# A two-layer decoder trunk: stacked filter taps, a bias as a row of the inverse transform, and vector and scalar work in another order

## What was changed

The taps come from the host as three stacked copies of 31 taps and a zero row (96 rows). One copy is multiplied high by high, one low by high and one high by low, so that a single matmul in the rounded type takes the place of a float32 one; ScalarE and VectorE form the high and low parts first. The taps' products move from blocks 4 to 7 to blocks 5 to 8, and their load moves behind that of block 4. The convolution's bias becomes one more row of the product that goes into the inverse transform, loaded by a small transfer; ScalarE then copies the inverse's result out, and VectorE only measures it. The casts of the first blocks come ahead of the squares of x and of two of the groups of x. Fewer dummy products keep the clock at the start, and those ahead of the layer norm are spread over its wait. In the value stage the eviction of a turn comes within that turn, the attention outputs of both heads come together, the splits of the heads are placed elsewhere, and the first block of the output product waits for fewer heads. At the end, the last block finishes one row group before the other, each row group is squared and scaled by itself, and the stores come in another order.

```diff
         out[:, h, 0:m] = forward[part, 0:block].T
         out[0:m, 2 + h, :] = inverse[part, 0:block]
         out[0:m, 4 + h, 0:taps - 1] = inverse[part, block:n]
-        out[0:taps, 6 + h, 0:m] = kernel[part, taps - 1 - np.arange(taps)].T
+        for copy in range(3):
+            out[32 * copy:32 * copy + taps, 6 + h, 0:m] = kernel[part, taps - 1 - np.arange(taps)].T
+    out[m, 2, :] = 1.0
     return out.astype(np.float32)
...
           attn_subln_g, attn_w_o, ffn_w_gate, ffn_w_up, ffn_dw, ffn_dw_b, ffn_w_down, rope_rows, dft_rows, out):
     _, T, D = x_in.shape
     F = ffn_w_gate.shape[2]
-    TAPS = conv_dw.shape[1]
+    STACK = conv_dw.shape[0]
+    TAPS = STACK // 3 - 1
     FTAPS = ffn_dw.shape[1]
     KD, KF, TB = D // P, F // P, T // P
     FPAD = FTAPS - 1
     HALF = (3 * (P + TAPS - 1) // 2 - 1) // 2
...
         dft_in = sb("dft_in", [P, 8, P], stack=start_mem)
-        rows_t = sb("rows_t", [TAPS, D], stack=start_mem)
+        rows_t = sb("rows_t", [STACK, D], stack=start_mem)
+        kern_op = sb("kern_op", [STACK, 2, P], F32R, stack=start_mem)
+        sb("before_conv", [P, 2 * TB * 2 * WIDE + TB * 2 * WIDE + 2 * 2 * WIDE + 2 * D + 2 * 6 * P
+                           - 8 * P - D - 2 * P], stack=start_mem)
+        taps_op = sb("taps_op", [STACK, D], F32R, stack=start_mem)
         start_mem.close()
         attn_mem = ExitStack()
...
                 cols = slice(WIDE * c, WIDE * (c + 1))
-                for n, v in enumerate((conv_b_in[0:1, D:2 * D], conv_b_in[0:1, 0:D], conv_dw_b[0:1, :])):
+                for n, v in enumerate((conv_b_in[0:1, D:2 * D], conv_b_in[0:1, 0:D])):
                     sp.dma_start(in_rows[:, c % 2, n, :], v[:, cols].to_broadcast([P, WIDE])
                                  ).then_inc(in_rows_loaded, 16)
+
+            def load_dw_bias(c):
+
+                if c == 0:
+                    sp.wait_ge(prod_cleared, 1)
+                else:
+                    sp.wait_ge(prod_split, 4 * c)
+                for b in range(TB):
+                    sp.dma_start(prod[HALF:ROWS, 2 * b, :], conv_dw_b[0:1, WIDE * c:WIDE * (c + 1)]
+                                 ).then_inc(dw_bias_loaded, 16)
             width = D // X_PARTS
...
-            sp.dma_start(rows_t[:, :], conv_dw[0]).then_inc(taps_loaded, 16)
+            conv_in_block(STAGES)
             sp.dma_start(dft_in[:, :, :], dft_rows).then_inc(dft_loaded, 16)
+            sp.dma_start(rows_t[:, :], conv_dw).then_inc(taps_loaded, 16)
             load_in_rows(0)
-            for at in range(STAGES, 2 * STAGES):
+            for at in range(STAGES + 1, 2 * STAGES):
                 conv_in_block(at)
             load_in_rows(1)
...
                 conv_in_block(at)
+                if at in (10, 17, 25):
+                    load_dw_bias((at - 9) // 8)
                 if at in (19, 27):
                     c = 2 + (at - 19) // 8
-                    sp.wait_ge(conv_kept, TB * (c - 1))
+                    sp.wait_ge(evacuated, BANKS + 4 * (c - 1))
                     load_in_rows(c)
...
-            for scaled_rows, cols in ((tail_scaled, slice(D - WIDE, D)), (row_scaled, slice(0, D - WIDE))):
-                for b in range(TB):
-                    sp.wait_ge(scaled_rows[b], 1)
-                    sp.dma_start(out_v[b][:, cols], resid[:, b, cols]).then_inc(stored, 16)
+            for b, scaled_rows, cols in ((0, tail_scaled, slice(D - WIDE, D)), (0, row_scaled, slice(0, D - WIDE)),
+                                         (1, row_scaled, slice(0, D - WIDE)), (1, tail_scaled, slice(D - WIDE, D))):
+                sp.wait_ge(scaled_rows[b], 1)
+                sp.dma_start(out_v[b][:, cols], resid[:, b, cols]).then_inc(stored, 16)
             sp.wait_ge(stored, 16 * 2 * TB)
...
                     act.wait_ge(prod_ready, 4 * c + 2 * b + m + 1)
-                    nc.scalar.activation(prod_op[0:HALF, b, m, 0, :], prod[0:HALF, 2 * b + m, :], ACT.Copy).then_inc(prod_high, 1)
+                    if b == 0 and m == 0:
+                        act.wait_ge(dw_bias_loaded, 16 * TB * (c + 1))
+                    nc.scalar.activation(prod_op[0:ROWS, b, m, 0, :], prod[0:ROWS, 2 * b + m, :], ACT.Copy).then_inc(prod_high, 1)
+
+            def keep_conv(c, b, banks):
+
+                act.wait_ge(inverse_done, TB * c + b + 1)
+                if (c, b) == (CH - 1, TB - 1):
+                    act.wait_ge(conv_measured, TB * CH)
+                nc.scalar.activation(conv[:, b, WIDE * c:WIDE * (c + 1)], banks[:, b, :], ACT.Copy).then_inc(conv_kept, 1)
+
+            def taps_hi():
+
+                act.wait_ge(taps_loaded, 16)
+                act.wait_ge(dft_loaded, 16)
+                nc.scalar.activation(kern_op[:, :, :], dft_in[0:STACK, 6:8, :], ACT.Copy).then_inc(taps_high, 1)
+                nc.scalar.activation(taps_op[:, :], rows_t[:, :], ACT.Copy).then_inc(taps_high, 1)
             def keep_taps(n):
...
             warm_up(ACT.Square)
+            x_hi(0)
             hi(0, (0, 0), 0)
-            x_hi(0)
             hi(0, (0, 0), 1)
             hi(0, (0, 1), 0)
+            hi(0, (0, 1), 1)
             x_hi(1)
-            hi(0, (0, 1), 1)
             for at in range(len(ORDER["conv_in"]) - 1):
                 c, j = divmod(at, 8)
                 hi(0, (0, at + 2), 0)
-                if at < 2:
-                    x_hi(at + 2)
-                if at < X_PARTS:
-                    x_squares(at)
+                if at in (2, 3):
+                    x_squares(2 * (at - 2))
+                    x_squares(2 * (at - 2) + 1)
                 if at == X_PARTS:
+                    taps_hi()
                     rms_root(STAT["input"])
                 if j == 4:
                     open_gate(c)
-                if 4 <= at < 8:
-                    keep_taps(2 * (at - 4))
-                    keep_taps(2 * (at - 4) + 1)
+                if 5 <= at < 9:
+                    keep_taps(2 * (at - 5))
+                    keep_taps(2 * (at - 5) + 1)
+                if 0 < c < CH - 1 and j == 6:
...
                 if c > 0 and j in (3, 4):
                     prod_hi(c - 1, j - 3)
                 hi(0, (0, at + 2), 1)
+                if at < 2:
+                    x_hi(at + 2)
                 if at == 6:
                     act.wait_ge(lam_summed, 1)
                     nc.scalar.activation(lam_exp[:, 0:2], lam_sum[:, 0:2], ACT.Exp).then_inc(lam_exped, 1)
                     nc.scalar.activation(sin_t[:, :], sin_t[:, :], ACT.Sin, scale=rope_c[:, 1:2]).then_inc(angle_acted, 1)
             last = CH - 1
             glu_hi(last)
+            for b in range(TB):
+                keep_conv(last - 1, b, acc)
             prod_hi(last, 0)
             prod_hi(last, 1)
+            keep_conv(last, 0, aux)
             hi(0, (0, B["conv_out"] + 1), 0)
             warm_up(ACT.Sqrt)
-            hi(0, (0, B["conv_out"] + 1), 1)
             for b in range(TB):
                 act.wait_ge(ln_ready, b + 1)
                 nc.scalar.activation(ln_root[:, b:b + 1], ln_mean[:, b, 1:2], ACT.Sqrt,
                                      bias=const[:, 1:2]).then_inc(ln_rooted, 1)
+            keep_conv(last, 1, aux)
             warm_up(ACT.Silu, 1)
...
             norm_quarter(0)
+            hi(0, (0, B["conv_out"] + 1), 1)
             def norm_hi(n, c, gain):
...
                         warm_up(ACT.Sqrt)
-                squares(n, CH - 1, C[name])
                 if gain is not None:
+                    squares(n, CH - 1, C[name])
                     norm_hi(n, CH - 1, gain)
-                rms_root(n)
+                    rms_root(n)
             def hidden_high(i, name, e):
...
+                    if j == 3 and not first:
+                        heads_hi(i - 1, 1)
                     hi(0, (0, B["v"] + 4 * i + j + 2), 1)
                     if first and j == 1:
                         exps(HEADS)
                         keep_probs(HEADS)
                     elif j == 0 and not first:
                         squares_of(i - 1, 0)
+                        squares_of(i - 1, 1)
                     elif j == 1 and not first:
                         root_of(i - 1, 0)
-                        squares_of(i - 1, 1)
+                        root_of(i - 1, 1)
                     elif j == 2 and not first:
-                        root_of(i - 1, 1)
                         heads_hi(i - 1, 0)
-                    elif j == 3 and not first:
-                        heads_hi(i - 1, 1)
             v_turn(0, True)
...
-            act.wait_ge(rms_ready, len(STAT))
-            act.wait_ge(gained, TB * (CH - 1))
-            rows = resid[:, 0, 0:D - WIDE]
-            nc.scalar.activation(rows, rows, ACT.Copy, scale=row_scale[:, STAT["down1"], 0:1]).then_inc(row_scaled[0], 1)
+            n = STAT["down1"]
+            for b in range(TB):
+                act.wait_ge(evacuated, BANKS + C["down1"] + TB * (CH - 1) + b + 1)
+                act.wait_ge(squared, TB * (CH * n + CH - 1) + b)
```

(193 more changed lines are left out.)

13 lines of the change are left out of this document (8 added, 5 removed).

## The computation

```python
def reference(x, ...):                      # x (1, 256, 2048) float32, two layers
    for i in range(2):
        h = rms_norm(x, norm_mix[i])
        mix = conformer_conv(h, ...) if i == 0 else diff_attention(h, positions, ...)
        x = x + mix
        h = rms_norm(x, norm_ffn[i])
        x = x + conv_ffn(h, ...)            # (silu(causal_dwconv(h @ w_gate, 3 taps)) * (h @ w_up)) @ w_down, width 5504
    return rms_norm(x, norm_final)

def conformer_conv(x, w_in, b_in, dw, dw_b, ln_g, ln_b, w_out, b_out):
    a, gate = split(x @ w_in + b_in, 2)     # 2048 -> 4096
    h = a * sigmoid(gate)
    h = causal_dwconv(h, dw, dw_b)          # 31 taps for each channel, plus a bias
    h = silu(layer_norm(h, ln_g, ln_b))
    return h @ w_out + b_out

def diff_attention(x, ...):                 # 8 heads, each with two score maps of 128 and values of 256
    q, k, v = split(x @ w_qkv, ...); q, k = partial_rope(q), partial_rope(k)
    a = softmax(q1 k1) - lam * softmax(q2 k2)              # causal
    return (rms_norm(a @ v, subln_g) * (1 - lam_init)) @ w_o
```

## The kernel as it stood

| what | value |
| --- | --- |
| time, median of 3 (lowest to highest) | 2175.28 us (2174.7 to 2177.27) |
| the profiled execution's own time | 2175.13 us |
| its span | 2173.3 us |
| PE busy | 2144.0 us, 99% of the span |
| PEld, DVE, ACT busy | 84%, 67%, 48% |
| bytes moved, mean rate | 399.57 MB, 184 GB/s |
| rate in the stretches 16 to 30, 30 to 40 and 40 to 76 us | 286, 257 and 203 GB/s |
| share of time in which the DMA engines were busy, same stretches | 0.87, 0.79, 0.61 |
| PE busy in 220 to 242 us, with its granted clock | 17.75 of 22.00 us, 0.88 |
| PE busy in 1265 to 1356 us, with its granted clock | 82.18 of 91.00 us, 0.98 |
| chain that ended last | PE 96%; DVE, DMA, SPq and ACT 1% each |

### Profiler output for the unedited kernel

One profiled execution on the slowest core, in us unless ns is written; L12 is line 12 of the kernel. 1 busy time (PEld: TensorE's weight loads), 2 busy tenths in 40 slices (PEclk: granted clock), 3 DMA queues, 4 the chain that ended last, 5 costly groups with the idle time before them and its releaser, 6 DMA issues.

```text
span 2173.3 us, 30564 instructions
## 1 busy us (share of the span) xinstructions
PE 2144.0 (99%) x11078; PEld 1822.1 (84%) x11078; DVE 1449.7 (67%) x2131; ACT 1044.7 (48%) x1479; POOL 40.1 (2%) x50
## 2 busy tenths in 40 slices
PE   8999999999999999999999999999999999999998
PEld 7788788888888888888888877888888888888886
DVE  5556767777777774544688866667777777764543
ACT  6444555544454444444554443554544454444443
POOL 7000000000000000000000000000000000000000
PEclk9999999999999999999999999999999999999999
DMA  7555356666666665555655544466666666656553
GB/s 246 196 188 189 129 181 177 191 193 185 185 190 193 184 187 199 184 192 189 187 168 174 185 162 155 155 188 183 190 192 184 185 192 193 183 194 217 189 190 110
DMA packets 513852, 399.57 MB, mean 184 GB/s; under 512 B 6535, under 2 KB 425313, under 8 KB 513505
## 3 DMA queue, kind: packets, MB, share of 16 engines
q1 hardware_dynamic: 513600, 398.67, 59.1%
q10 hardware_dynamic: 192, 0.07, 0.0%
HBM read 396.61 MB, written 2.10 MB: 183 GB/s over the span
## 4 chain that ended last, share of the span: by engine, by line
PE 96%; DVE 1%; DMA 1%; SPq 1%; ACT 1%; issue 0%; DVEq 0%; ACTq 0%
PE acc L1352 35%; PE acc L1357 17%; PE acc L1383 12%; PE acc L1384 12%; PE acc L1385 12%; PE acc L1610 1%; PE acc L1612 1%; PE acc L1611 1%; DMA sb_stage<-in_conv_w_in 1%; PE aux L1399 0%; PE aux L1621 0%; PE aux L1448 0%; PE aux L1569 0%; ACT sb_w_hi L519 0%; DVE sb_w_lo L820 0%; PE aux L1466 0%
## 5 line engine op out<-in xcount | busy, mean ns | idle before, releaser
L820 DVE TENSOR_TENSOR sb_w_lo<-sb_stage,sb_w_hi 128x1024 fp32r<-128x1024 f32 x744 | 907.2, 1222 | 532.8 <-ACT sb_w_hi L519 529.2
L519 ACT ACTIVATE sb_w_hi<-sb_stage 128x1024 fp32r<-128x1024 f32 x744 | 781.8, 1053 | 679.4 <-PE acc L1385 392.7
L1352 PE MATMUL acc<-sb_normed,sb_w_hi 128*128 128x512 f32 x3264 | 1027.4, 396 | 0.0
L1357 PEld LDWEIGHTS acc<-sb_normed,sb_w_lo 128*128 128x128 f32 x3264 | 613.1, 188 | 144.9
L1357 PE MATMUL acc<-sb_normed,sb_w_lo 128*128 128x256 f32 x3264 | 641.4, 278 | 0.0
L1352 PEld LDWEIGHTS acc<-sb_normed,sb_w_hi 128*128 128x128 f32 x3264 | 497.7, 189 | 0.6
L1383 PE MATMUL acc<-sb_w_hi,sb_hidden 128*128 128x512 f32 x688 | 267.9, 389 | 0.0
L1385 PE MATMUL acc<-sb_w_hi,sb_hidden 128*128 128x512 f32 x688 | 267.7, 389 | 0.0
L1384 PE MATMUL acc<-sb_w_lo,sb_hidden 128*128 128x512 f32 x688 | 267.7, 389 | 0.0
L525 ACT ACTIVATE sb_corr<-acc 128x256 f32<-128x256 f32 x204 | 76.9, 377 | 210.5 <-PE acc L1357 210.4
L1385 PEld LDWEIGHTS acc<-sb_w_hi,sb_hidden 128*128 128x128 f32 x688 | 129.1, 188 | 27.0
(11 more groups left out here) (185 smaller groups left out, 1612.7 us busy)
## 6 DMA issues: line engine op xcount, KB each, us to landing
sb_stage<-in_ffn_w_gate SPq DMA_DIRECT2D x86, 1024.0 KB, 5.4
sb_stage<-in_ffn_w_up SPq DMA_DIRECT2D x86, 1024.0 KB, 5.4
sb_stage<-in_ffn_w_down SPq DMA_DIRECT2D x80, 1024.0 KB, 4.9
sb_stage<-in_attn_w_qkv SPq DMA_DIRECT2D x48, 1024.0 KB, 5.3
sb_stage<-in_conv_w_in SPq DMA_DIRECT2D x31, 1024.0 KB, 6.4
sb_stage<-in_conv_w_out SPq DMA_DIRECT2D x16, 1024.0 KB, 4.9
sb_stage<-in_attn_w_o SPq DMA_DIRECT2D x16, 1024.0 KB, 4.9
sb_stage<-in_ffn_w_down SPq DMA_DIRECT2D x8, 768.0 KB, 4.3
```

Of the source, the lines that this page charges most:

```text
L519: nc.scalar.activation(w_hi[:, (2 * first + h) % PIECES, 0:size], stage[:, first % STAGES, off:off + size], ACT.Copy).then_inc(hi_ready, 1)
L820: nc.vector.tensor_tensor(w_lo[:, slot, 0:size], stage[:, first % STAGES, off:off + size], w_hi[:, slot, 0:size].bitcast(F32), ALU.subtrac ...
L1352: nc.tensor.matmul(acc[:, bank, :], w_hi[:, slot, q * P:(q + 1) * P], operand[:, k, :], start=begin, stop=False, skip_group_check=True)
L1357: return nc.tensor.matmul(acc[:, bank, T:2 * T], w_lo[:, slot, q * P:(q + 1) * P], operand[:, k, 0:T], start=False, stop=end, skip_group_c ...
```

## Forecast, written ahead of the run

TensorE, busy for 99% of the span, was taken to bound the kernel. Terms of 5.5 + 10 + 2 + 4 + 2.5 = 24 us gave 2151.5 us, with a range of 2146 to 2160 us.

## On the chip

New time over old: 0.9867, so faster.

| | before | changed |
| --- | --- | --- |
| time, median (lowest to highest) | 2176.28 us (2174.7 to 2178.61, 4 runs) | 2147.74 us (2146.68 to 2148.17, 4 runs) |
| ratio, 95% interval | | 0.9867 (0.985 to 0.9884) |
| span of the profiled execution | 2173.3 us | 2144.9 us |

A forecast was written before the change was run, and what follows sets the result against it.

The forecast's parts named there:

- What bounds the kernel: TensorE, busy for 99% of the span; only its work or waits count; weight stream bounds nothing after 40 us.
- The taps' products: In four blocks, float32 products of about 1.9 us become two rounded products of 0.23 us: 5.5 us saved.
- The value stage: Three TensorE waits of 3.2, 1.5 and 4.1 us go, plus 1.5 us of half clock: 10 us together.
- The start: Three waits for weights, 2.4 us, shrink by block 4 loaded before the taps and casts ahead of squares: 2 us.
- The convolution's end: Ahead of the layer norm VectorE loses a 1.12 us cast and four 0.6 us additions; ScalarE returns part: 4 us.
- The kernel's end: Serial chain from last eviction to last scaling; one row group goes ahead and the last store is smaller: 2.5 us.
- The way to a slower kernel: Larger taps and casts make weights of blocks 5 to 9 late; 25 us or more lost, 2178 us; chance 0.01.

The follow-up runs named there:

- wo_wait_back: The changed kernel with only the first block's wait of the attention's output product put back (twelve heads' tiles instead of eight): 2154.57 us.
- v_only: The kernel before with only the value stage's part of the change: 2165.35 us against 2175.85 us, ratio 0.9949.

## Review

### Why the prediction came out right in its total, and where it missed

The main cause of the 28.5 us is that waits and products were taken out of TensorE's own sequence, which is busy for 99% of the span. The largest part, 11.6 us, is the value stage; put alone into the kernel before it took the time from 2175.85 to 2165.35 us, and between the same two products of that stage it saved the same 11.6 us. By the traces the rest is 10.0 us up to the end of the convolution's input product, 4.7 us at the convolution's end and 2.0 us at the kernel's end.

What bounds the kernel: the forecast said TensorE, and that only its work or its waits count. This was right: TensorE is busy for 99% of the span before and after. From the convolution's end to the value stage, a thousand microseconds that the change does not touch, the lead grew by only 0.1 us.

The taps' products: the forecast gave 5.5 us for replacing float32 by the rounded type, though its own terms, 1.9 less 0.46 us in each of four blocks, add up to 5.8. Float32 put back alone cost 5.0 us (2152.71 against 2147.74 us), so the mechanism is right. Between the two traces the four pairs saved 6.6 us: a pair with 31 rows in float32 costs 2.11 us, one with 96 rows in float32 1.73 us and one in the rounded type 0.46 us. The 1.5 us beyond the type were not forecast, and their cause stays open.

The value stage: 10 us were forecast, 8.8 us of waits and 1.5 us of half clock; it was 11.6 us. Mechanism right, size a little low. With only the output product's old wait put back, TensorE stood for 4.7 us and then ran some eight products at 0.43 instead of 0.23 us (granted clock 0.50): 6.8 us in all. So this wait cost 2.1 us more than its length.

The start is the step that failed. The forecast gave 2 us, because block 4 of the weights would be loaded ahead of the taps and casts would come ahead of squares, and it counted the taps' threefold size as a cost. The loads are what it had wrong. Putting the old load order back into the changed kernel cost nothing (2147.82 against 2147.74 us), with the large taps ahead of block 4. What mattered was the number of rows of the taps' load, which the forecast did not mention. With 31 rows the packets of this load run one after another, from 19.21 to 31.74 us in the kernel before; the rate sinks to 26 GB/s, a sixteenth of 410, in two places of 24 to 40 us, and block 4 of the weights, issued at 15.8 us, is cast at 38.3 us. The change makes it 96 rows. With the taps sent as 31, 64 and 1 rows in the changed kernel (and the loads in their old order) block 4 was cast at 40.8 us instead of 29.6 us, TensorE waited 6.7 us, and the kernel took 2157.97 instead of 2147.82 us, 10.2 us more. In the kernel before, one row of zeros added to the load was worth 2.3 us (interval 0.4 to 4.6 us, from the ratio). The two sizes differ, as far as the traces tell, for two reasons. The old casts and dummy products had TensorE late anyway: it reached block 4 at 39.8 us and not at 36.6 us. And block 4 itself was cast 2.4 us later in the run with three transfers. Whether moving block 4 ahead of a load of 31 rows would have done as well was not tried. With 32 rows in the kernel before, 32 such packets are through within 19.12 to 22.14 us, and with 96 rows, in the load order of before, 96 of them within 19.09 to 23.41 us; no stretch at 26 GB/s stands ahead of the cast of block 4 there. Which numbers of rows spread in this way was not shown beyond 31, 32 and 96.

From the first product to the last but one inverse transform the lead grew by 8.0 us. The taps' pairs are 6.6 us of it. The rest, 1.4 us, is about what the waits make: 2.4 us for weights went, and 0.9 us ahead of the first pair of the taps' products came. The first product came 2.0 us sooner in these two profiles, and 0.7 us on the average of all profiles; the forecast had no term for the fewer dummy products at the start. Eight dummy products put back cost 2.0 us (2149.75 us). Together the start gave 3.4 us beside the taps' products, for the 2 us forecast. How much of it is due to casts going ahead of squares was not tried by itself. What the kernel before shows is that with 32 rows two of its three waits, 1.2 us, stay, and they are not there in the changed kernel with either order of the loads.

The convolution's end: 4 us were forecast, 4.7 us measured. VectorE lost its additions of the bias and a cast, and the 3.7 us wait of TensorE ahead of the layer norm's transposes went: from the last inverse product to the first transposes it is 4.25 us instead of 7.70 us. TensorE then met no half clock: the granted clock in 220 to 242 us went from 0.88 to 1.00, and the stretch up to the second transposes took 9.49 instead of 10.77 us. The cast put back alone cost 0.6 us, not its 1.2 us. One reason is that TensorE's own dummy products, 4.0 us, now end last ahead of the transposes in the chain of waits, so part of the cast hides behind them. The other is that the output product gave part back by a wait that no longer came. The cast was thus counted too high. The additions and the clock were not tried one by one.

The kernel's end: 2.5 us were forecast, as one row group would go ahead of the other; 2.0 us came. It does go 2.0 us ahead, but ScalarE, once it has that group's scale, first scales 1536 columns and only then squares the other group, 0.9 us after it could (its eviction ends at 2137.03 us, the square starts at 2137.95 us).

The way to a slower kernel, in which the larger taps and their casts push the weights late and every block waits, did not come. The rate in 16 to 30 us rose from 286 to 338 GB/s, and TensorE's one wait beside the taps' casts, ahead of their first pair of products, is 0.9 us long.

That the total came out within the range is in part luck, as the start gave its gain for another reason than the one forecast. Measured by the traces, the taps' products, the value stage, the start and the convolution's end were each forecast too low, by 1.1, 1.6, 1.4 and 0.7 us, and the kernel's end too high by 0.5 us.

### What to carry to other kernels

Where a small load stands on the queue ahead of the critical stream, look at its number of rows. Here 31 rows held the stream up, and 32 or 96 did not (block 4 cast at 38.33 us, by 34.93 us and at 29.61 us); a row of padding was enough. In the DMA view this load showed in stretches at a sixteenth of the highest rate, 26 of 410 GB/s. Not every such stretch costs something: the changed kernel has one at 20 to 24 GB/s from 41 to 44 us, of packets of 512 bytes and with a busy share of 0.07, while the small loads for the feed-forward are on the queue, and no wait of TensorE for weights follows it.

Where one engine is busy for 99% of the span, list its waits and put each product a block behind what it needs: here that was worth the wait, and in some places the products at half clock behind it (6.8 us for a wait of 4.7 us in wo_wait_back). For a part that starts sooner, look at what it will wait for next: in v_only the first product came 0.6 us sooner, block 4 was cast at 38.38 us (38.33 us before), and nothing was gained at the start.

### What was not expected of the hardware

A 248 KB load of 31 rows held back 1 MB loads behind it: with it block 4 was cast at 38.3 and 40.8 us, with 96 rows at 29.6 us and with 32 rows within 32.9 to 34.9 us. The 31 packets of 8 KB ran one after another, over 12.5 us, while 32 of them took 3.0 us from the first start to the last end. After a wait of TensorE of only 1.9 us, ahead of block 4, seven products ran at 0.43 us instead of 0.23 us, while after one of 1.1 us in the kernel before none did. The length of the wait does not decide it alone: after waits of 1.6 to 1.9 us ahead of the first product, in the changed kernel and its variants, the next eleven products followed at 0.23 us each.
